# Depthwise convolution on four column strips over time-shifted copies

**Trace summary.** How to read it: one execution, slowest core, us unless ns; L and a number is a source line. 1 busy time by engine, 2 the same in 40 slices (tenths; PEclk the granted TensorE clock), 3 DMA queues, 4 the chain that set the end, 5 groups by cost and what they waited for, 6 DMA issues and landing times.

```text
span 2082.8 us, 32747 instructions; the slowest of 8 cores (2063.3 to 2082.8 us)
## 1 busy us (share of the span) xinstructions
PE 1807.6 (87%) x13533; PEld 1228.9 (59%) x13582; DVE 503.0 (24%) x893; ACT 503.1 (24%) x917; POOL 144.7 (7%) x108
## 2 busy tenths in 40 slices
PE   2796588878786499978978999999999998899998
PEld 1354465655554245534445666666666667799987
DVE  3115433553543222212430111111111110000004
ACT  4215544454544223332111000000100000000101
POOL 0000001111010210000000000000000000000000
PEclk9997789999998699989979999999999999899998
DMA  9566075655561269105526866776667789567444
GB/s 232 123 81 122 28 100 73 99 88 102 84 105 37 65 74 155 17 2 147 159 53 63 82 73 76 81 78 63 73 81 72 81 97 187 87 74 95 57 77 165
DMA packets 253471, 187.94 MB, mean 90 GB/s; under 512 B 3067, under 2 KB 246139, under 8 KB 249007
## 3 DMA queue, kind: packets, MB, share of 16 engines
q0 software_dynamic: 202048, 111.15, 46.8%
q1 hardware_dynamic: 51277, 74.68, 12.2%
HBM read 270.96 MB, written 27.91 MB: 143 GB/s over the span
## 4 chain that ended last, share of the span: by engine, by line
PE 81%; ACT 5%; DVE 4%; issue 4%; DMA 4%; another core or an unknown queue 1%; POOL 0%; DVEq 0%; ACTq 0%; SPq 0%; POOLq 0%
PE PS L450 43%; PE PS L722 15%; PE PS L525 5%; PE PS L643 5%; PE PS L302 3%; PE PS L337 3%; DMA arena<-xall 2%; PE PS L472 1%; ACT arena L746 1%; DMA arena<-sc 1%; DVE arena L1175 1%; PE PS L704 1%; DMA arena<-w_up 1%; PE PS L633 1%
## 5 line engine op out<-in xcount | busy, mean ns | idle before, releaser
L450 PE MATMUL PS<-arena 128*128 128x344 bf16 (+3 forms) x6144 | 938.3, 315 | 15.1 <-DMA arena<-w_up 10.3
L450 PEld LDWEIGHTS PS<-arena 128*128 128x128 bf16 x6144 | 603.4, 99 | 328.7 <-issue 16.7
L722 PE MATMUL PS<-arena 128*128 128x256 bf16 x2816 | 314.8, 276 | 14.2 <-DMA arena<-w_down 13.4
L722 PEld LDWEIGHTS PS<-arena 128*128 128x128 bf16 x2816 | 277.9, 99 | 49.4 <-issue 14.6
L1387 DVE TENSOR_TENSOR arena<-PS,arena 128x352 bf16<-128x352 f32 (+1 forms) x132 | 68.5, 519 | 563.3 <-PE PS L450 563.3
L976 ACT ACTIVATE arena<-PS 128x352 f32<-128x352 f32 (+1 forms) x132 | 60.6, 459 | 554.6 <-PE PS L450 554.6
L525 PE MATMUL PS<-arena 128*128 128x512 bf16 x482 | 111.4, 390 | 11.3 <-DVE arena L1253 5.4
L285 PE MATMUL PS<-arena 128*128 128x128 bf16 (+2 forms) x288 | 31.2, 296 | 94.4 <-ACT arena L755 65.2
L643 PE MATMUL PS<-arena 128*128 128x512 bf16 x437 | 99.0, 385 | 1.4 <-ACT arena L968 0.9
L994 ACT ACTIVATE arena<-arena 128x256 bf16<-128x256 f32 x64 | 26.7, 417 | 298.4 <-DVE arena L1419 298.4
L1419 DVE TENSOR_TENSOR arena<-PS,arena 128x256 f32<-128x256 f32 x64 | 27.2, 424 | 289.6 <-PE PS L722 280.7
(11 more groups left out here) (190 smaller groups left out, 1179.4 us busy)
## 6 DMA issues: line engine op xcount, KB each, us to landing
arena<-xall SPq DMA_DIRECT2D x24, 1024.0 KB, 9.1
arena<-w_in POOLq DMA_DIRECT2D x24, 1024.0 KB, 14.3
arena<-w_gate POOLq DMA_DIRECT2D x22, 1024.0 KB, 17.4
arena<-w_up POOLq DMA_DIRECT2D x22, 1024.0 KB, 21.7
arena<-w_down POOLq DMA_DIRECT2D x8, 2816.0 KB, 26.9
arena<-w_in POOLq DMA_DIRECT2D x4, 2048.0 KB, 37.5
arena<-sh SPq DMA_DIRECT2D x16, 512.0 KB, 4.3
shn<-arena SPq DMA_DIRECT2D x16, 512.0 KB, 3.2
```

What stands on the lines that cost most here:

```text
L450: ins = e.matmul(ps(b)[:, 0:n], w[:, k, m * 128:(m + 1) * 128], src3[:, k, c0:c0 + n], start=(k == 0), stop=(k == 15))
L722: ins = e.matmul(ps(j % 7)[:, 0:256], hm3[:, k, ti * 128:ti * 128 + 128], w[:, k, :], start=(k == 0), stop=(k == NFF - 1))
```

**Starting point.**

| what | before |
|---|---|
| median of 3 runs | 2082.89 us (2082.16 to 2105.0) |
| profiled execution | 2084.29 us, span 2082.8 us |
| TensorE busy | 1807.6 us (87%) |
| ScalarE / VectorE busy | 503.1 / 503.0 us |
| mean granted clock by core | 0.941 to 0.946 |
| convolution matmuls (L525) | 732.8 to 934.1 us, 482 recorded of 496 |
| 820 to 850 us | TensorE busy 29.89, ScalarE 8.55, VectorE 7.31 us of 30; DMA share 0.66 |
| wait of TensorE for the history products (L569 for L1482) | 22.3 us |
| one Square eviction of 128x512 (L890) | 687 ns |

**Reference program.**

```python
z = rmsnorm(h, g_mix) @ w_in                       # D = 2048, 6144 columns
q, f, i, og, ga, gb = split(z)                     # four of 1024 columns for the recurrence, two for the conv
# group A: gated linear recurrence, 8 heads -> o_a
u = ga * sigmoid(gb)                               # (B, T, 1024)
ucat = concatenate([conv_buf, u], axis=1)          # 30 rows of history ahead
c = conv_general_dilated(ucat, conv_w[:, None, :], window_strides=(1,), padding='VALID',
                         feature_group_count=1024) + conv_b   # depthwise, 31 taps
cg = c.reshape(B, T, 8, 128)
mu = mean(cg, -1);  var = mean((cg - mu) ** 2, -1) # normalised over each group of 128 channels
o_b = silu(((cg - mu) * rsqrt(var + EPS)) * gn_g + gn_b)
h = h + concatenate([o_a, o_b], -1) @ w_out
h = h + (silu(rmsnorm(h) @ w_gate) * (rmsnorm(h) @ w_up)) @ w_down
```

**Change tried.** The 128 channels of a group are split into four strips of 32. For strip q, four copies of its 32 rows of u, each shifted by one more time step, fill the 128 partitions of U4[:, q, :]. One matmul with 128 rows and 32 columns then does four taps of a strip, and eight of them (32 taps, the last one zero) do its convolution; the four strips write to four partition ranges of the same PSUM bank. The 16 SBUF-to-SBUF copies of a group are issued by ScalarE between its evacuations. The mean is no longer in the matrices: ScalarE writes c + b to SBUF, TensorE adds -1/128 of its sum over the channels to the bank, then the Square and the variance matmul follow. Around it, the history product moves behind group 2 and its loads start earlier, the result cr has two buffers, the last three groups are interleaved with the partial output products, the w_out loads have other waits, and the first w_up load no longer waits for the output projection (L1503 and L1509 before).

```diff
-        rS = T(37608, 128)
+        U4_ = [T(33640 + i * 2104, 2104).bitcast(BF).rearrange("p (s t) -> p s t", t=1052) for i in range(2)]
+        D4_ = [T(37848 + i * 512, 512).bitcast(BF).rearrange("p (s j c) -> p s j c", j=8, c=32) for i in range(2)]
         csq = T(22808, 512).bitcast(BF)
-        cr = T(23320, 1024)
+        cr_ = [T(38872, 1024), T(23320, 1024)]
         tail = T(24344, 512)
...
 
             def back_conv(g):
-                D3, u = Dg_[g % 2], ub_[g % 3]
+
+                D4, U4 = D4_[g % 2], U4_[g % 2]
                 e.wait_ge(v_cv.s, v_cv.at("D", g))
-                e.wait_ge(v_cu.s, v_cu.at(3 * g + 2))
-                if g:
-                    e.wait_ge(v_cv.s, v_cv.at("cr", g - 1))
+                e.wait_ge(d_U[g % 2].s, d_U[g % 2].at(g))
+                if g == 6:
+                    e.wait_ge(v_cu.s, v_cu.at(23))
+                elif g:
+                    e.wait_ge(v_cv.s, v_cv.at("cr", g - 1 if g < 7 else 5))
                 else:
                     e.wait_ge(v_rec.s, v_rec.at("on", 3, 3))
-                    e.wait_ge(v_cx.s, v_cx.at("cbc"))
+                    e.wait_ge(v_rec.s, v_rec.at("T", 3, 15))
                 for hf in range(2):
-                    for j in range(31):
-                        ins = e.matmul(ps(4 + hf), D3[:, j, :], u[:, hf * 512 + j:hf * 512 + j + 512],
-                                       start=(j == 0), stop=(j == 30))
+                    for j in range(8):
+                        for q in range(4):
+                            t0 = hf * 512 + 4 * j
+                            ins = e.matmul(ps(cbank(g) + hf)[32 * q:32 * q + 32, :], D4[:, q, j, :],
+                                           U4[:, q, t0:t0 + 512], start=(j == 0), stop=False, skip_group_check=True)
                     ins.then_inc(p_cv.on("c", g, hf), 1)
 
-            def back_norm(g):
+            def back_mean(g):
+
+                for hf in range(2):
+                    e.wait_ge(a_cv.s, a_cv.at("cb", g, hf))
+                    e.matmul(ps(cbank(g) + hf), negb, csq[:, hf * 512:hf * 512 + 512], start=False, stop=True,
+                             skip_group_check=True).then_inc(p_cv.on("m", g, hf), 1)
+
+            def back_var(g):
+                if g:
+                    e.wait_ge(a_cv.s, a_cv.at("rs", g - 1))
                 for hf in range(2):
                     e.wait_ge(a_cv.s, a_cv.at("sq", g, hf))
-                    if g:
-                        e.wait_ge(a_cv.s, a_cv.at("rs", g - 1))
-                    else:
-                        e.wait_ge(v_cx.s, v_cx.at("cS"))
-                    if g == 4:
-                        e.wait_ge(v_misc.s, v_misc.at("tail", 0))
-                    e.matmul(ps(6 + hf), onesb, csq[:, hf * 512:hf * 512 + 512], start=True,
-                             stop=True).then_inc(p_cv.on("n", g, hf), 1)
+                    ins = e.matmul(ps(6 + hf), onesb, csq[:, hf * 512:hf * 512 + 512], start=True, stop=True)
+                ins.then_inc(p_cv.on("n", g), 1)
 
             def tails(half):
...
-                if g + 3 < 8:
-                    front_unit(g + 3, 0)
-                back_norm(g)
-                if g + 3 < 8:
-                    front_unit(g + 3, 1)
-                    front_unit(g + 3, 2)
+                front_unit(g + 3, 0)
+                back_mean(g)
+                front_unit(g + 3, 1)
+                back_var(g)
+                front_unit(g + 3, 2)
+                if g == 0:
+                    oS_norm()
                 if g == 1:
                     misc_free()
                     tails(0)
-                if g == 6:
...
-                    tails(1)
-                    e.wait_ge(v_cx.s, v_cx.at("cS2"))
-                    misc_free()
-                    e.matmul(ps(3)[:, 0:128], idc_f, cS, start=True, stop=True).then_inc(p_cx.on("cm"), 1)
+                if g == 2:
+                    hist()
+            def out_part(j):
+
+                cb = OUT_ORDER[j][1]
+                e.wait_ge(d_wo[cb].s, d_wo[cb].at())
+                if j == 0:
+                    e.wait_ge(v_cu.s, v_cu.at(23))
+                elif j == 1:
+                    e.wait_ge(v_cx.s, v_cx.at("rS"))
+                else:
+                    e.wait_ge(v_cv.s, v_cv.at("cr", 6))
+                e.wait_ge(a_cv.s, a_cv.at("mix", 4))
+                for k in range(13):
+                    e.matmul(ps(out_b(j)), mix3[:, k, 0:128], wo[cb][:, k, :], start=(k == 0), stop=False)
+
+            misc_free()
+            tails(1)
+            for h in range(8):
+                e.wait_ge(v_rec.s, v_rec.at("mix", h // 2, 3, h % 2))
+            back_conv(5)
+            out_part(0)
+            back_mean(5)
+            back_conv(6)
+            back_var(5)
+            e.wait_ge(v_cx.s, v_cx.at("cS2"))
+            misc_free()
+            e.matmul(ps(3)[:, 0:128], idc_f, cS, start=True, stop=True).then_inc(p_cx.on("cm"), 1)
+            back_mean(6)
             e.wait_ge(a_cx.s, a_cx.at("cSq"))
-            e.wait_ge(v_cv.s, v_cv.at("cr", 7))
-            e.matmul(ps(4)[:, 0:128], onesb, cSq, start=True, stop=True).then_inc(p_cx.on("cn"), 1)
+            e.matmul(ps(3)[:, 128:256], onesb, cSq, start=True, stop=True).then_inc(p_cx.on("cn"), 1)
+            back_conv(7)
+            back_var(6)
+            out_part(1)
+            back_mean(7)
+            out_part(2)
+            back_var(7)
+            out_part(3)
...
 
-            def back(g):
+            def shift(g):
+
+                e.wait_ge(v_cu.s, v_cu.at(3 * g + 2))
+                if g >= 2:
+                    e.wait_ge(p_cv.s, p_cv.at("c", g - 2, 1))
+                elif g == 1:
+                    e.wait_ge(p_rec.s, p_rec.at("dS", 3, 3, 1))
+                U4, u = U4_[g % 2], ub_[g % 2]
+                for q in range(4):
+                    for d in range(4):
+                        ins = e.dma_start(out=U4[d * 32:d * 32 + 32, q, :], in_=u[q * 32:q * 32 + 32, d:d + 1052])
+                        if q == 3 and d == 3:
+                            ins.then_inc(d_U[g % 2].on(g, by=16), 16)
+                        else:
+                            ins.then_inc(d_U[g % 2].on(g, q, d, by=16), 16)
+
+            def back_cb(g):
                 for hf in range(2):
                     e.wait_ge(p_cv.s, p_cv.at("c", g, hf))
                     if g:
-                        e.wait_ge(p_cv.s, p_cv.at("n", g - 1, hf))
-                    e.activation(out=csq[:, hf * 512:hf * 512 + 512], in_=ps(4 + hf), func=AF.Square,
-                                 bias=cbc[:, g:g + 1]).then_inc(a_cv.on("sq", g, hf), 1)
+                        e.wait_ge(p_cv.s, p_cv.at("n", g - 1))
+                    e.activation(out=csq[:, hf * 512:hf * 512 + 512], in_=ps(cbank(g) + hf), func=AF.Identity,
+                                 bias=vcol(V_CB + g)).then_inc(a_cv.on("cb", g, hf), 1)
+
+            def back_sq(g):
+                for hf in range(2):
+                    e.wait_ge(p_cv.s, p_cv.at("m", g, hf))
+                    e.activation(out=csq[:, hf * 512:hf * 512 + 512], in_=ps(cbank(g) + hf), func=AF.Square,
+                                 bias=vcol(V_CB + g)).then_inc(a_cv.on("sq", g, hf), 1)
 
             def back_rs(g):
-                e.wait_ge(p_cv.s, p_cv.at("n", g, 1))
-                if g:
-                    e.wait_ge(a_cv.s, a_cv.at("mix", g - 1))
+                cr = cr_[g % 2]
+                e.wait_ge(p_cv.s, p_cv.at("n", g))
+                if g >= 2:
+                    e.wait_ge(a_cv.s, a_cv.at("mix", g - 2))
...
                         for gi, s in SMP3_AT[n3]:
                             smp_step(3, gi, s)
                         n3 += 1
+                    if g and bi == 0:
+                        shift(g - 1)
...
-            e.wait_ge(a_cx.s, a_cx.at("oln"))
-            e.activation(out=oSr, in_=oSr, func=AF.Exp, scale=-0.5).then_inc(a_cx.on("ors"), 1)
-            for g in range(8):
-                back(g)
-                if g + 3 < 8:
-                    front_unit(g + 3, 0)
+            for g in range(5):
+                back_cb(g)
+                front_unit(g + 3, 0)
+                back_sq(g)
+                if g:
+                    shift(g + 2)
+                front_unit(g + 3, 1)
                 back_rs(g)
-                if g + 3 < 8:
-                    front_unit(g + 3, 1)
-                    front_unit(g + 3, 2)
+                front_unit(g + 3, 2)
+                if g == 0:
+                    e.wait_ge(p_cx.s, p_cx.at("on"))
+                    e.activation(out=oSr, in_=ps(3)[:, 0:128], func=AF.Ln, bias=EPS).then_inc(a_cx.on("oln"), 1)
+                    e.wait_ge(a_cx.s, a_cx.at("oln"))
+                    e.activation(out=oSr, in_=oSr, func=AF.Exp, scale=-0.5).then_inc(a_cx.on("ors"), 1)
...
-                    e.activation(out=cSq, in_=ps(3)[:, 0:128], func=AF.Square).then_inc(a_cx.on("cSq"), 1)
+            back_cb(5)
+            shift(7)
+            back_sq(5)
```

(226 more changed lines are left out.)

77 lines of the change are left out of this document (37 added, 40 removed).

**Predicted.** TensorE was taken to bound the convolution stage, at 28.35 us a group. The terms -70 - 25 - 10 - 5 + 3 + 20 summed to -87 us, giving 1996 us, range 1960 to 2040.

**After the run.** The edit saved 3.4% of the run time.

The changed kernel took 2014.49 us (median of 4 runs, 2011.74 to 2213.76) against 2085.36 us for the kernel before on the same chip (4 runs, 2082.16 to 2105.0). The ratio is 0.9661, 95% interval 0.9627 to 0.9694: faster. The profiled execution took 2017.2 us with a span of 2015.5 us (2082.8 before).

What follows compares the result with a forecast made beforehand.

Steps and rivals of the forecast that it cites:

- The strips run side by side and save 70 us: Convolution stage, TensorE: a group's 64 narrow matmuls take 4.5 us in place of 13.3, 70 us less over eight groups.
- Moving the history product saves 25 us: Before the convolution: loads and GpSimd products hold TensorE from 696.15 to 727.76 us, then a 4.21 us build; about 25 us goes.
- The w_up wait of 10.3 us goes: Start of the FFN: the 10.3 us wait mostly goes, as the w_up load no longer waits for the output projection.
- The interleaved output partials save 5 us, and the 16 mean matmuls cost 3 us: Convolution stage: interleaved partials save some 5 us at its end; the added mean matmuls cost 3.4 us, entered as 3.
- ScalarE and the copies' landing cost 20 us together: Convolution stage: ScalarE, with 6 us of issues a group, needs about 16 of 19.7 us; stalls and late copies charged 20 us.
- The copies meet the w_out loads and land late: Convolution stage: copies meet w_out loads and must land some 12 us after issue for VectorE's buffer; within the 20 us charge.
- Slower, if the strips run one after another and a copy's issue costs ScalarE 1.5 us: Convolution stage: 13.7 us of matmuls, 34 us periods, near 2092 us in all; slower by over 2% given 0.03.

**Why the prediction was right in direction and range, and where its sum failed.**

Forecast: faster, 1996 us, within 1960 to 2040, that is 87 us less than before. Measured: 2014.49 us, ratio 0.9661, 71 us less. **The main cause is that four matmuls on four different column strips run side by side:** a group's convolution went from 13.3 to 3.64 us, 77 us over eight groups. With the same matmuls all on one strip a group took 13.97 us and the kernel 2088.49 us, ratio 1.0038, 79 us more than the change.

- *The strips run side by side and save 70 us.* Right, a little small: 4.5 us a group was forecast, 3.64 us measured. The Trainium skill (TensorE: Matmul & The Clock Gate, Part 3) gives 2.38x for three column tiles; four measured 3.8x here.
- *Moving the history product saves 25 us.* This did not show in full in the changed kernel: on the slowest core its first convolution matmul came only 9.1 us earlier (723.7 against 732.8 us), by the medians of the cores 14 us. TensorE's wait for the products is gone (22.3 us of the 31.6 us for which the forecast had it held), but ScalarE issues the copies of the first two groups inside the recurrence, 10 us each, and the recurrence waits for it. With the copies issued by SyncE the first matmul came at 703.3 us, 29.5 us earlier. So a gain of that size is there, and ScalarE's issues took most of it back; how much of it is the move's own is not shown, as the move by itself was not run.
- *The w_up wait of 10.3 us goes.* Right: TensorE's list of waits after has no such wait, and the lead over the kernel before grows from 53.7 to 64.1 us at that place.
- *The interleaved output partials save 5 us, and the 16 mean matmuls cost 3 us.* Not tested by a run. In the traces of the slowest cores it is 82.5 us before and 49.4 us after from the sixth group's first convolution matmul to the second token tile's first output matmul; 29 of these 33 us are the three shorter convolutions, so some 4 us are left for both and the rest of the new order.
- *ScalarE and the copies' landing cost 20 us together.* **This is the step that failed, in size and in place.** A copy's issue was taken as 0.372 us from SyncE's larger DMAs; on ScalarE it took 0.60 us at the median and a copy came every 0.63 us, 10 us a group in place of 6. The sum then compared ScalarE's total work with the period. But the issues stand in one block ahead of the Tanh, Ln and Exp that the next projection and convolution wait for, so the block is on the chain though ScalarE is not full: the first five periods were 24.9 to 28.4 us in place of 19.7. And the two blocks in the recurrence were not in the sum at all. Moving the issues alone to SyncE brought 40 us (1974.21 us, ratio 0.9470), and 48 us once SyncE issued its loads of the stored history ahead of them (1961.88 us, ratio 0.9429). Without any copies the kernel was 57 us faster than the change (1956.23 us, ratio 0.9389). That is uncertain by some 20 us, as the interval of the last kernel is wide, but the profiled spans say the same (63 us). So about 57 us stood where 20 were charged.
- *The copies meet the w_out loads and land late.* No cost in the period: with the copies on SyncE and without any copies it was 19.85 us both times, though the DMA share was over 1 with the copies. The median copy landed 2.1 us after its issue from ScalarE and 3.4 us from SyncE. Between the kernel with the copies late on SyncE and the one without copies lie 8 us (ratios 0.9429 and 0.9389); that is inside the interval of the latter (0.9302 to 0.9477) and stays open.
- *Slower, if the strips run one after another and a copy's issue costs ScalarE 1.5 us.* Neither happened: a group took 3.64 us and an issue 0.60 us. The first half, brought about by writing all to one strip, costs 79 us.

That the time still fell within 20 us of the forecast is in part luck. The charge for the copies was some 37 us too small, and the gains were some 20 us larger than forecast: without the copies the kernel was 127 us faster than before (ratio 0.9389), where the sum has 107 us without its charge. Both sizes carry the same uncertainty of some 20 us.

The Trainium skill (Trainium Kernel Development and Optimization, Key Constraints) says that DMAs from the SyncE, ScalarE and GpSimd queues run on the same 16 engines and that issuing from several of them only saves the sequencer's issue time. The runs agree as far as they go: with the same copies and bytes, and only the issuer changed, the kernel took 40 us less.

**What to carry to other kernels.**

A narrow stationary matrix is no cheaper by itself; it pays when its neighbours in the instruction order go to other column strips, so put the strip in the innermost loop. Count DMA issues as work of the engine that makes them, in one block, and ask what stands behind the block in that engine's list rather than how full the engine is; small copies belong on the engine whose list holds nothing that is awaited. Moving them can shift a delay to the next list: on SyncE one block of copies ahead of a load of the stored history brought TensorE a wait of 14.8 us, and issued behind that load only 1.4 us of it were left.

**What the runs showed of the hardware that was not expected.**

Issued strip by strip, eight convolution matmuls on one strip and then eight on the next, the 64 of a group took 8.04 us, neither the 3.64 us of strips in turn nor the 13.97 us of one strip: some overlap of a strip's work with the next strip's remains. How it comes about no run here tells.

The issue time of a DMA differs by its kind: 0.372 us at the median for a 512 KB store on SyncE, 0.576 us (SyncE) and 0.597 us (ScalarE) for a copy of 65.8 KB within SBUF. The size in bytes is not what sets it.

A wait costs more than its length. After waits of 3.25 and 4.34 us for ScalarE TensorE's next 16 matmuls of 356 columns took 3.95 and 4.18 us in place of 2.58. The granted clock was 1.00 up to the first of these waits, 0.50 from 798 to 800 us, right behind it, that is 1.2 GHz in place of 2.4, and 1.00 again from 802 us on. The Trainium skill (TensorE: Matmul & The Clock Gate, "What's actually happening") tells that the clock is gated down after idle time; the trace agrees.
